# The second layer's first two projection blocks, interleaved by token halves, with the token sums moved ahead of block 1's results

**Trace summary.** How to read it: one execution, slowest core, us unless ns; L and a number is a source line. 1 busy time by engine, 2 the same in 40 slices (tenths; PEclk the granted TensorE clock), 3 DMA queues, 4 the chain that set the end, 5 groups by cost and what they waited for, 6 DMA issues and landing times.

```text
span 2195.6 us, 46237 instructions
## 1 busy us (share of the span) xinstructions
PE 2148.9 (98%) x17635; PEld 1948.5 (89%) x17635; DVE 1462.7 (67%) x3017; ACT 1016.9 (46%) x1970; POOL 220.9 (10%) x365
## 2 busy tenths in 40 slices
PE   8999999999999999999999999999999999999998
PEld 8999999999999655589999999999999995555998
DVE  5878655447787777664578876645577867777544
ACT  5333333435564566532343333335356546666233
POOL 0000000000000234400010000000000003333000
PEclk9999999999999999999999999999999999999999
DMA  6655567663224487763265554867442246779531
GB/s 234 188 158 156 148 173 191 158 192 135 101 97 78 85 136 131 151 209 104 83 189 163 168 154 117 226 159 192 112 158 90 86 115 90 123 117 228 167 97 42
DMA packets 405572, 312.70 MB, mean 142 GB/s; under 512 B 224313, under 2 KB 376313, under 8 KB 404072
## 3 DMA queue, kind: packets, MB, share of 16 engines
q1 hardware_dynamic: 399784, 268.70, 48.2%
q0 software_dynamic: 5568, 41.05, 5.2%
HBM read 282.80 MB, written 77.09 MB: 164 GB/s over the span
## 4 chain that ended last, share of the span: by engine, by line
PE 79%; DVE 9%; DMA 3%; SPq 2%; ACT 2%; DVEq 2%; issue 2%; POOL 1%; ACTq 0%
PE ps L1065 28%; PE ps L1051 10%; PE ps L1344 7%; PE ps L1265 6%; PE ps L1365 4%; PE ps L1290 2%; PE ps L1517 2%; PE ps L1548 2%; PE ps L1486 2%; PE ps L1823 2%; PE ps L1636 2%; DMA w_raw<-in_w_in 2%; PE ps L1310 1%; PE ps L1259 1%; PE ps L1644 1%
## 5 line engine op out<-in xcount | busy, mean ns | idle before, releaser
L462 DVE TENSOR_TENSOR wL<-w_raw,wH 128x2048 fp32r<-128x2048 f32 (+1 forms) x75 | 172.4, 2298 | 112.0 <-ACT wH L456 107.3
L1065 PE MATMUL ps<-hH,wH 128*128 128x272 f32 x1088 | 226.1, 289 | 2.7 <-DVE wL L462 2.5
L1065 PE MATMUL ps<-hH,wL 128*128 128x272 f32 x1088 | 226.2, 289 | 0.0
L1065 PE MATMUL ps<-hL,wH 128*128 128x272 f32 x1088 | 225.0, 288 | 0.0
L503 ACT ACTIVATE wpH<-w_raw 128x512 fp32r<-128x512 f32 x168 | 101.9, 623 | 159.7 <-DMA w_raw<-in_w_in 90.5
L1065 PEld LDWEIGHTS ps<-hH,wH 128*128 128x128 f32 x1088 | 171.3, 189 | 4.7 <-DVE wL L462 4.4
L1065 PEld LDWEIGHTS ps<-hH,wL 128*128 128x128 f32 x1088 | 171.0, 189 | 0.0
L1065 PEld LDWEIGHTS ps<-hL,wH 128*128 128x128 f32 x1088 | 170.6, 188 | 0.0
L456 ACT ACTIVATE wH<-w_raw 128x2048 fp32r<-128x2048 f32 (+1 forms) x76 | 145.7, 1917 | 19.8 <-DMA w_raw<-in_w_in 10.5
L993 POOL TENSOR_SCALAR pr<-pr,inv,zg 128x512 f32<-128x512 f32 (+2 forms) x192 | 118.2, 625 | 324.0 <-DVE inv L3311 324.0
L1344 PE MATMUL ps<-chH,w1H 128*128 128x256 f32 x512 | 148.1, 289 | 0.0
(11 more groups left out here) (459 smaller groups left out, 5986.7 us busy)
## 6 DMA issues: line engine op xcount, KB each, us to landing
w_raw<-in_w_in SPq DMA_DIRECT2D x59, 1024.0 KB
rows_keep<-in_cache_kv SPq DMA_DIRECT2D x256, 128.0 KB, 3.3
craw<-rows_keep SPq DMA_DIRECT2D x32, 1024.0 KB, 7.0
w_raw<-in_w_in SPq DMA_DIRECT2D x64, 256.0 KB
k_sel<-in_cache_kv SPq DMA_DIRECT2D x128, 128.0 KB, 4.8
v_sel<-in_cache_kv SPq DMA_DIRECT2D x128, 128.0 KB
out_new_win_sample<-in_state_win POOLq DMA_DIRECT2D x16, 1016.0 KB, 5.3
w_raw<-in_w_out_a SPq DMA_DIRECT2D x8, 1024.0 KB
```

What stands on the lines that cost most here:

```text
L462: dve.tensor_tensor(block_part(wL, b), block_part(w_raw, b), block_part(wH, b).bitcast(F32), ALU.subtract).then_inc(w_lo, 1)
L1065: last = nc.tensor.matmul(ps[:, bank + hf, 0:HALF], st, x[:, k, hf * HALF:(hf + 1) * HALF], start=k == 0 and w is wH and x is xH, stop=k = ...
```

**Timings so far.**

- time, median of 3 runs: 2193.37 us (2193.13 to 2199.48)
- the profiled execution: its own time, its span: 2197.44 us, 2195.6 us
- busy share of the span: TensorE, VectorE, ScalarE, GpSimd: 98%, 67%, 46%, 10%
- mean granted TensorE clock: 0.998
- chain that ended last, by engine: TensorE 79%, VectorE 9%, DMA 3%

**Computes.**

```python
def _project(x, pos, ln_g, w_in):
    h = _rms_norm(x, ln_g)
    z = jnp.einsum('btd,dc->btc', h, w_in)
    ...
    (ba, ca, xa, za, q, kc, vc, ks, vs, kw, vw, g_br, zb, g_mix) = jnp.split(z, cuts, axis=-1)

def reference(...):
    for i in range(DEPTH):
        ba, ca, xa, za, ... = _project(xp, pos_p, ln_g[i], w_in[i])
        u = ca * xa
        conv_y, tail = _short_conv(u, jnp.zeros_like(u[:, :CONV_W - 1]), conv_w[i])
        yb = _nsa_prompt(q, kc, vc, ks, vs, kw, vw, gbr, cmp_k, cmp_v)
        xp = _merge(xp, ba * conv_y, za, yb, zb, gmix, p_prompt[i], *merge_w)
```

**Patch.** In layer 2 block 0 runs over the first token half, then block 1 over the first half (its two products with high weights for all chunks, then the one with low weights), then block 0 and block 1 over the second half. Block 1 uses PSUM banks 6, 7, 4 and 5. The matmuls of the second half's norm sums move from chunk 3 to chunk 6 of block 0, and the roots' matmul from chunk 6 to chunk 2 of block 1. ScalarE makes block 1's high weights in two halves among the first half's chunks, VectorE both low halves ahead of the second half's chunks. The first half's chunks rotate through four buffers of `t_f` instead of two, with looser waits. VectorE runs the token quarters and the token sums right behind the second half's low parts, and so ahead of block 2's low weights and of block 1's `shifted`. Layer 1 keeps its order; its block 1 high weights are made by two instructions in place of one.

```diff
@@ -80,6 +80,8 @@
     elif _b - 1 not in SEVEN:
         if _b == B_OB:
             W_HIGHS += [(_b, "part 0"), (_b, "part 1")]
+        if _b == 1:
+            W_HIGHS.append((_b, "high 0-3"))
         W_HIGHS.append((_b, "high"))
         if _b == 1:
             W_LOWS.append((_b, "low 0-3"))
@@ -463,11 +465,20 @@
 
         def make_low_half(dve, l, b, k):
 
-            if k == 0:
-                dve.wait_ge(w_hi, high_done(l, b))
-                parts_free(dve, l, b)
+            dve.wait_ge(w_hi, high_done(l, b, "high" if k else "high 0-3"))
+            parts_free(dve, l, b)
             to, frm, high = (w[:, b % 2, k:k + 4, 0:BW] for w in (wL, w_raw, wH))
             dve.tensor_tensor(to, frm, high.bitcast(F32), ALU.subtract).then_inc(w_lo, 1)
+
+        def make_high_half(act, l, b, k):
+
+            raw_in(act, l, b)
+            parts_free(act, l, b)
+            act.activation(wH[:, b % 2, k:k + 4, 0:BW], w_raw[:, b % 2, k:k + 4, 0:BW], ACT.Copy).then_inc(w_hi, 1)
+
+        def half_bank(b, jj, half):
+
+            return (6, 4)[half] + jj if b else 2 * jj + half
 
         def last_tokens(half):
 
@@ -932,7 +943,7 @@
                 if l:
                     for c in range(KT):
                         pool.wait_ge(h_hi, 12 + c + 1)
-                        pool.tensor_tensor(hL[:, c, 0:SPLIT], t_f[:, c % 2, 0:SPLIT], hH[:, c, 0:SPLIT].bitcast(F32), ALU.subtract).then_inc(h_lo, 1)
+                        pool.tensor_tensor(hL[:, c, 0:SPLIT], t_f[:, c % 4, 0:SPLIT], hH[:, c, 0:SPLIT].bitcast(F32), ALU.subtract).then_inc(h_lo, 1)
                     for c in range(1, KT, 2):
                         pool.wait_ge(h_hi, 12 + KT + c + 1)
                         pool.wait_ge(h_lo, 12 + KT + c)
@@ -1079,24 +1090,44 @@
                         if k == KT - 1:
                             last.then_inc(tile, 1)
 
-            def first_tiles(l):
-
-                for half in range(2):
-                    a0, a1 = last_tokens(half)
-                    pe.wait_ge(pl_free if half else pl_sg, PLN * l - 1)
-                    for k in range(KT):
-                        if half == 0 and k == 3:
-                            pe.wait_ge(sq_sum, 2 * l)
-                            norm_sums(1, 5, 0, ss_ready)
-                        elif half == 0 and k == 6:
-                            roots_across(1)
-                        pe.wait_ge(h_lo, 12 + KT * half + k + 1)
-                        for jj in range(2):
-                            for w, x in ((wH, hH), (wH, hL), (wL, hH)):
-                                last = nc.tensor.matmul(ps[:, 2 * jj + half, 0:a1 - a0], w[:, 0, k, jj * P:(jj + 1) * P], x[:, k, a0:a1],
-                                                        start=k == 0 and w is wH and x is hH, stop=k == KT - 1 and w is wL)
-                            if half and k == KT - 1:
-                                last.then_inc(tile, 1)
+            def half_products(b, half, k, parts):
+
+                a0, a1 = last_tokens(half)
+                for jj in range(2):
+                    for w, x in parts:
+                        last = nc.tensor.matmul(ps[:, half_bank(b, jj, half), 0:a1 - a0], w[:, b, k, jj * P:(jj + 1) * P], x[:, k, a0:a1],
+                                                start=k == 0 and w is wH and x is hH, stop=k == KT - 1 and w is wL)
+                    if half and k == KT - 1:
+                        last.then_inc(tile, 1)
+
+            ALL = ((wH, hH), (wH, hL), (wL, hH))
+
+            def first_blocks(l):
+
+                pe.wait_ge(pl_sg, PLN * l - 1)
+                for k in range(KT):
+                    if k == 6:
+                        pe.wait_ge(sq_sum, 2 * l)
+                        norm_sums(1, 5, 0, ss_ready)
+                    pe.wait_ge(h_lo, 12 + k + 1)
+                    half_products(0, 0, k, ALL)
+                pe.wait_ge(pl_sg, PLN * l)
+                pe.wait_ge(pl_free, PLN * l)
+                for k in range(KT):
+                    if k % 4 == 0:
+                        pe.wait_ge(w_hi, high_done(l, 1, "high" if k else "high 0-3"))
+                    if k == 2:
+                        roots_across(1)
+                    half_products(1, 0, k, ALL[:2])
+                for k in range(KT):
+                    if k % 4 == 0:
+                        pe.wait_ge(w_lo, low_done(l, 1, "low" if k else "low 0-3"))
+                    half_products(1, 0, k, ALL[2:])
+                for k in range(KT):
+                    pe.wait_ge(h_lo, 12 + KT + k + 1)
+                    half_products(0, 1, k, ALL)
+                for k in range(KT):
+                    half_products(1, 1, k, ALL)
 
             def rows_turned(tt, bank):
 
@@ -1164,14 +1195,16 @@
                         if b in SEVEN:
                             seven(l, b)
                             continue
+                        if l and i == 0 and kind < 2:
+                            if kind == 0:
+                                w_ready(l, b)
+                                pe.wait_ge(cv_act, nth(cv_act, 12 * l))
+                                first_blocks(l)
+                            continue
                         if b == 1:
                             pe.wait_ge(w_lo, low_done(l, b, "low 0-3"))
                         else:
                             w_ready(l, b)
-                        if i + kind == 0:
-                            pe.wait_ge(cv_act, nth(cv_act, 12 * l))
-                            first_tiles(l)
-                            continue
                         for jj in range(2):
                             q = 2 * kind + jj
                             if l + i == 0 and q == 2:
@@ -1191,7 +1224,7 @@
                             if kind == 1:
                                 pe.wait_ge(cv_dve, nth(cv_dve, 8 * l + 2 * i + (jj - 1)))
                             elif kind > 1:
-                                pe.wait_ge(cv_act, conv_in(l, i, kind - 2, jj))
+                                pe.wait_ge(cv_act, conv_in(l, i, kind - 2, 1 if l and i == 0 and kind == 3 else jj))
                             fm_tile(b, jj, 2 * (q % 4), hH, hL, rest=low_done(l, b) if b == 1 and jj == 0 else None)
 
 
@@ -1921,7 +1954,7 @@
 
                 a0, a1 = last_tokens(half)
                 act.wait_ge(h_f, 4 + KT * half + c + 1)
-                act.activation(hH[:, c, a0:a1], t_f[:, c % (4 if half else 2), a0:a1], ACT.Copy).then_inc(h_hi, 1)
+                act.activation(hH[:, c, a0:a1], t_f[:, c % 4, a0:a1], ACT.Copy).then_inc(h_hi, 1)
 
             def first_high(k):
 
@@ -1954,7 +1987,8 @@
                 if c == 1:
                     first_high(4)
                 elif c == 4:
-                    make_high(act, 0, 1)
+                    make_high_half(act, 0, 1, 0)
+                    make_high_half(act, 0, 1, 4)
             residual_rows(2, 4)
             residual_rows(3, 6)
             act.wait_ge(s_zero, 1)
@@ -1965,12 +1999,6 @@
                 if l:
                     for c in range(KT):
                         next_high(1, c)
-                        if c == 2:
-                            raw_in(act, l, 1)
-                            parts_free(act, l, 1)
-                            act.activation(wH[:, 1, 0:4, 0:BW], w_raw[:, 1, 0:4, 0:BW], ACT.Copy)
-                        elif c == 5:
-                            act.activation(wH[:, 1, 4:KT, 0:BW], w_raw[:, 1, 4:KT, 0:BW], ACT.Copy).then_inc(w_hi, 1)
 
                 def ahead(b):
 
@@ -2022,10 +2050,12 @@
                             ahead(b + 1)
                         for jj in range(2):
                             act.wait_ge(tile, tiles_to(l, b, jj))
-                            if l and b == 0:
+                            if l and kind < 2 and i == 0:
+                                if kind == 1:
+                                    act.wait_ge(cv_used, nth(cv_used, 8 * l + jj - 1))
                                 for half in range(2):
                                     a0, a1 = last_tokens(half)
-                                    last = act.activation(cv_in[:, 0, jj, a0:a1], ps[:, 2 * jj + half, 0:a1 - a0], ACT.Copy)
+                                    last = act.activation(cv_in[:, kind, jj, a0:a1], ps[:, half_bank(b, jj, half), 0:a1 - a0], ACT.Copy)
                                 last.then_inc(cv_act, 1)
                                 continue
                             bank = bank2(2 * ((2 * kind + jj) % 4))
@@ -2523,10 +2553,12 @@
                 square(l, 11)
                 if mid:
                     next_high(0, 5)
+                    make_high_half(act, l + 1, 1, 0)
                     next_high(0, 6)
                     act.wait_ge(ss_ready, 3)
                     norm_std(1, 5, 0)
                     next_high(0, 7)
+                    make_high_half(act, l + 1, 1, 4)
 
             act.wait_ge(y_sum, 2)
             norm_std(1, 1, 504)
@@ -2573,7 +2605,7 @@
             def next_scaled(l, half, c):
 
```

(25 more changed lines are left out.)

**Predicted.** TensorE, busy from block 2 on, was to carry the boundary's loss to the end: 3.8 us later start plus 1.3 us slow matmuls less 0.4 us in block 3, 4.7 us slower: 2198.0 us, range 2192.0 to 2202.0.

**Outcome.** The kernel needs nearly the same time, 0.24% more.

The changed kernel takes 2199.88 us (median of 13 runs, 2196.06 to 2208.71) against 2194.2 us before (13 runs, 2192.57 to 2199.48). The ratio is 1.0024 with a 95% interval of 1.0014 to 1.0034: slower by 0.24%, or 0.0024 x 2194.2 = 5.3 us. The profiled execution took 2200.17 us, its span is 2198.1 us. The busy shares are those of before but for one point of VectorE (TensorE 98%, VectorE 66%, ScalarE 46%, GpSimd 10%). A difference this small shows in no share; it has to be read at the boundary of the layers.

What follows compares the result with a forecast made beforehand.

Steps and rivals of the forecast that it cites:

- The mechanism: Layer 2: block 2's low weights wait behind token sums and residual copy, so TensorE stands some 7 us, then is slow.
- block 2's late start: Layer boundary: block 2's weights are ready at 1135.8 us, so block 2 starts 3.8 us later than before.
- the slow matmuls behind the stand: Start of block 2: TensorE is slow at first after standing, losing 1.3 us.
- The term that was mis-sized: Residual's copy to HBM: issued by GpSimd at 1118.46 us, it lands 9.7 us later, at 1128.2 us, holding the token sums.
- less traffic beside the copy: Layer boundary: less traffic beside the residual's copy may give back the microsecond that the norm sums' new place costs.
- The norm sums' later place: Block 0's second token half: moving the norm sums makes that half's chain about a microsecond later.
- The last link: VectorE, from copy's landing to block 2's weights: token sums 5.3 us, then low weights 2.3 us, ready at 1135.8 us.
- How long TensorE stands: Ahead of block 2: TensorE stands some 7 us, from near 1128 us until block 2's weights at 1135.8 us.
- What the interleave gives: Blocks 0 and 1, layer 2: first-half products fill TensorE's waits, some 4 us ahead; both end near 1128 us, not 1132.0.
- 18 matmuls in 3.59 us: Block 0's chain of waits: 0.20 us each against block 1's 0.128 us, a loss of 1.3 us.
- The saving foretold: Block 3: its parts come earlier and save about 0.4 us.
- The rival of the prediction: Copy lands by 1123.5 us, holding nothing; block 2 starts 0.9 us earlier, about 2192.1 us; no separate chance given.

**Why the prediction held, and which of its terms were off.**

The prediction was 2198.0 us, slower than before by 4.7 us, and most likely within 0.3%. Measured were 2199.88 us and a ratio of 1.0024 (1.0014 to 1.0034), 5.3 us slower. The mechanism was right and several sizes were off. That 4.7 us came so close is partly luck: block 2's late start was put too high and the slow matmuls behind the stand too low.

**The main cause of the measured loss.** In layer 2 VectorE makes block 2's low weights behind the token sums, and the sums behind the landing of the residual's copy. TensorE needs those weights at the start of block 2, stands for 4.3 us (5.0 us in a second execution), and then runs part of the time at half the clock. With the low weights put ahead of the sums and all else of the change kept, the kernel took 2191.03 us (ratio 0.9992, 0.9983 to 1.0001), 7.0 us less than the changed one; with the sums moved alone in the kernel before it took 2198.21 us (ratio 1.0023, 1.0014 to 1.0032), nearly the whole loss without the interleave. In the trace of the changed kernel VectorE takes its instructions in their order: block 2's high weights were there at 1124.45 us, but the low ones, behind the sums, began at 1129.78 us. The Trainium skill (PSUM — Partial Sum Buffer, Engine vs sequencer instructions) states that VectorE's queue is strictly first in, first out; the trace agrees, by these 5.3 us.

**The late start of block 2.** Foretold were 3.8 us later than before. Measured in layer 2 from the first matmul of block 0, block 2 starts at 31.8 us, against 28.8 us in a second profile of before and 30.3 us in the one that the prediction had: 3.0 or 1.5 us. The term that was mis-sized is the copy. It was taken at 9.7 us to landing, as before, and took 7.0 us (7.7 in another execution). Two other transfers had moved away from it. GpSimd's next one, 1,016 KB, waits for the end of block 0, which the interleave puts off. It was issued 1.2 us behind the copy before and 4.0 us behind it in the changed kernel. GpSimd's timeline, the kernel before and then the changed one:

```profile
1119.63 0.51 POOL L947 DMA_DIRECT2D out_new_win_sample<-in_state_win  x1 [0.59 <-PE ps L1096]
```

```profile
1121.65 0.51 POOL L958 DMA_DIRECT2D out_new_win_sample<-in_state_win  x1 [3.46 <-PE ps L1098]
```

The other is block 3's weight load of 1 MB, in SyncE's queue (again before and then changed; the end of the merged line is this load's):

```profile
1098.62 22.72 SPq L714 DMA_DIRECT2D w_raw<-in_w_in  x2
```

```profile
1097.29 13.15 SPq L725 DMA_DIRECT2D w_raw<-in_w_in  x2
```

Block 1's low weights are made earlier now, so its buffer comes free earlier, and the load is issued by 1110.4 us, ahead of the copy, instead of 1121.3 us, during it. But it did not move data beside the copy before either. The DMA queues of the kernel before (packets, MB, share of 16 engines), first from 1118.4 to 1127 us, where SyncE's queue q1 has no packet, then q1 from 1127 to 1131 us:

```profile
q0 software_dynamic: 158, 3.20, 99.4%
```

```profile
q1 hardware_dynamic: 993, 0.99, 70.2%
```

The 3.20 MB of GpSimd's queue q0 are its two transfers; the load's 1 MB follows behind them.

With only the sums moved, both transfers were where they are before, and the copy took 9.8 us. In the three other profiles where both had moved (the changed one profiled again, low weights ahead of the sums, the stand filled) it took 7.7, 7.0 and 7.0 us. With the copy issued some 10 us earlier, the load was issued during it and GpSimd's transfer long after it: 8.1 us. So the load by itself doesn't account for 9.7 us. What each of the two is worth wasn't tried. The prediction named less traffic beside the copy, but only as something that may give back a microsecond.

The norm sums' later place was to cost the second half's chain about a microsecond. VectorE's first chunk of the second half came 10.2 us after block 0's first matmul, against 9.05 us in the first profile of before and 7.5 us in the second, so 1.1 or 2.7 us later; the copy was issued after 17.3 us, against 16.8 and 15.3 us. The last link was sized well: from the copy's landing to block 2's start the prediction had 5.3 + 2.3 = 7.6 us; it took 1132.12 - (1117.62 + 6.96) = 7.5 us.

**How long TensorE stands.** Foretold were some 7 us (7.8 us by the prediction's own times, 1135.8 - 1128), measured 4.3 us. The copy was 2.7 us shorter, and block 1 ended about 1.2 us later than foretold, 27.6 us after block 0's first matmul in place of 1128 - 1101.65 = 26.4 us. The copy is only a part of the stand: with it issued ahead of GpSimd's last low parts the wait for it vanished, and the stand was still 2.7 us.

**What the interleave gives.** Foretold were some 4 us on TensorE up to the end of block 1. Blocks 0 and 1 end 27.6 us after block 0's first matmul; before it was 30.3 us in the first profile and 28.8 us in the second. So the gain is 2.7 us against the execution that the prediction had before it, and 1.2 us against the other. With the low weights of block 2 made in time, the rest of the change is worth about 1.8 us (ratio 0.9992, an interval that reaches 1, so the gain is not clear of noise); in the trace it is 1.6 us, 1.2 us up to the end of block 1 and 0.4 us in blocks 2 and 3. The error was to read 18 matmuls in 3.59 us as a fixed cost of waiting for chunks: the 1.3 us above full pace were a fall of the clock to 0.66 in that one execution, and in the next they took 2.32 us.

**The slow start after the stand.** Foretold were 1.3 us, from the same 18 matmuls. Blocks 2 and 3 took 26.8 us, and 24.1 us in the kernel with the low weights first, which has no stand: 2.7 us, and 26.07 - 24.14 = 1.9 us in the second execution. The stand is the cause: with 32 matmuls put into it, which compute nothing that is used, block 2 started as late as in the changed kernel (31.8 us) but blocks 2 and 3 took 24.2 us, at a granted clock of 1.00. The Trainium skill (TensorE: Matmul & The Clock Gate, What's actually happening) states that the engine's clock gate is set by how busy the engine has been recently. The trace agrees: at the same VectorE load the clock fell behind the idle stand (0.61 and 0.71 over two stretches of 5 us) and not behind the filled one.

**Block 3.** The saving foretold, about 0.4 us, is the 0.33 us wait for its low weights, which is gone: they were begun at 1134.83 us, 24 us before the end of block 3, which itself takes 12.

**The sum.** 3.0 us of a later start and 26.8 - 24.5 = 2.3 us in blocks 2 and 3 make the 5.3 us, against the second profile of before. Against the first, which the prediction had, they are 1.5 and 2.2 us, 3.7 us together. The rival of the prediction, that the copy lands so early that it holds nothing, came half true: it landed at 1124.58 us, and VectorE waited 1.66 us for it. But even with no such wait at all, the copy issued earlier, the kernel was slower than before, 2197.02 us, ratio 1.0015 (1.0005 to 1.0024): in its trace block 2 still started 1.4 us later than in the second profile of before, and blocks 2 and 3 took 1.2 us more.

**What stays open.** Why the clock fell behind a wait of 1.33 us in one execution of the kernel before and not in another wasn't tried. How often it falls in the timed runs isn't known either; that most of the timed ratios fit the second profile suggests that it is not the usual case. Why SyncE's load moved no data until GpSimd's transfers were through wasn't tried either.

**What to carry to other kernels.**

When work is moved forward on an engine that runs in order, ask what it is moved in front of: a wait in it (here the landing of a DMA) is put on everything behind it, and what TensorE needs next has to go first. Price a stand of TensorE with what comes after it: here 4.3 us of standing cost 2.7 us more in slow matmuls, and 5.0 us in a second execution 1.9 us. Before a difference of a few microseconds is read from one trace, profile the kernel again: one stretch of this kernel differed by 1.6 us between two executions, a third of the effect.

**What the runs showed of the hardware that was not expected.**

The granted clock can fall behind short waits, and doesn't always: in block 0 of the kernel before a wait of 1.33 us was followed by 0.66 over 5 us in one execution and by 1.00 in another. Around a gap of 2.7 us between matmuls (the copy issued earlier) it was 0.72, then 0.94, over two stretches of 5 us; around 4.3 us, 0.61 and 0.71.

GpSimd's copy of 2,176 KB took 9.7 to 9.8 us to land with its next transfer of 1,016 KB issued 1.2 us behind it and a 1 MB load of SyncE issued during it (both profiles of before, and the sums moved alone). With the load alone issued during it, it took 8.1 us, and with neither so close 7.0 to 7.7 us. SyncE's load moved no data while GpSimd's transfers ran: issued at 1121.3 us in the kernel before, its packets come from 1127 us on.
